# The order of work at the seams between stages in an eight-core float32 block kernel

**Profiler page.** The page is one execution under the profiler, slowest core; times in us unless marked ns, Lnnn a source line. Parts: engine busy times, 40 slices in busy tenths (PEclk is TensorE's granted clock), DMA queues, the critical chain, the costliest instruction groups (busy, mean ns, idle before and its releaser), DMA issues.

```text
span 717.0 us, 12042 instructions; the slowest of 8 cores (713.1 to 717.5 us)
## 1 busy us (share of the span) xinstructions
PE 620.4 (87%) x4566; PEld 552.5 (77%) x4566; DVE 523.0 (73%) x1278; ACT 328.6 (46%) x694; POOL 91.8 (13%) x137
## 2 busy tenths in 40 slices
PE   9899999999999999988998999999998896332314
PEld 8899999888888689978998999999997763110101
DVE  2889997999999853267649888877887955567344
ACT  3754413476766771055547555545548461201001
POOL 2020120000000100001201111111000113242351
PEclk9999999999999999999999999999999999555555
DMA  8767766333334565655545999998874567999995
GB/s 231 233 201 206 243 205 229 142 133 124 109 111 151 177 192 162 190 176 176 149 135 154 309 301 296 316 290 275 275 225 128 161 226 242 320 338 339 330 336 212
DMA packets 39288, 156.82 MB, mean 219 GB/s; under 512 B 4864, under 2 KB 5216, under 8 KB 35520
## 3 DMA queue, kind: packets, MB, share of 16 engines
q1 hardware_dynamic: 26688, 96.22, 43.7%
q0 software_dynamic: 12544, 59.85, 25.7%
HBM read 154.87 MB, written 0.13 MB: 216 GB/s over the span
## 4 chain that ended last, share of the span: by engine, by line
PE 68%; DMA 16%; DVE 6%; ACT 4%; POOL 3%; issue 2%; SPq 1%; POOLq 0%; DVEq 0%; ACTq 0%
PE bank L454 13%; PE bank L429 11%; DMA arena<-in_experts,arena 9%; PE bank L422 7%; PE bank L423 7%; PE bank L424 7%; PE bank L431 5%; DMA ring_raw<-in_stream 5%; PE bank L715 3%; DMA arena<-in_late 2%; PE bank L608 2%; DVE ring_lo L1674 2%; PE bank L643 1%; ACT ring_hi L1210 1%; POOL arena L1187 1%
## 5 line engine op out<-in xcount | busy, mean ns | idle before, releaser
L1674 DVE TENSOR_TENSOR ring_lo<-ring_raw,ring_hi 128x1024 fp32r<-128x1024 f32 x132 | 160.5, 1221 | 55.5 <-ACT ring_hi L1210 55.2
L1210 ACT ACTIVATE ring_hi<-ring_raw 128x1024 fp32r<-128x1024 f32 x132 | 138.3, 1055 | 101.5 <-DMA ring_raw<-in_stream 60.3
L429 PE MATMUL bank<-operand_parts,ring_hi 128*128 128x416 f32 x416 | 129.2, 372 | 4.5 <-DVE operand_parts L1940 2.4
L454 PE MATMUL bank<-arena,ring_raw 128*128 128x208 f32 (+1 forms) x592 | 114.5, 347 | 1.0 <-DVE arena L1740 0.6
L454 PEld LDWEIGHTS bank<-arena,ring_raw 128*128 128x128 f32 x592 | 103.5, 190 | 8.7 <-issue 5.0
L431 PE MATMUL bank<-operand_parts,ring_lo 128*128 128x208 f32 x416 | 108.1, 260 | 0.0
L1765 DVE SCALAR_TENSOR_TENSOR arena<-arena 128x256 f32<-128x256 f32 x240 | 99.9, 477 | 1.5 <-ACT arena L1299 0.9
L1052 PE MATMUL bank<-arena 128*32 128x256 f32 x256 | 28.8, 623 | 67.2 <-DVE arena L2306 67.1
L429 PEld LDWEIGHTS bank<-operand_parts,ring_hi 128*128 128x128 f32 x416 | 78.9, 190 | 6.2 <-DVE ring_lo L1674 2.7
L431 PEld LDWEIGHTS bank<-operand_parts,ring_lo 128*128 128x128 f32 x416 | 80.2, 193 | 0.1
L422 PE MATMUL bank<-operand_parts,ring_hi 128*128 128x256 f32 (+1 forms) x272 | 78.5, 289 | 0.7 <-DVE ring_lo L1674 0.6
(11 more groups left out here) (345 smaller groups left out, 1081.2 us busy)
## 6 DMA issues: line engine op xcount, KB each, us to landing
ring_raw<-in_stream SPq DMA_DIRECT2D x179, 512.0 KB, 4.8
arena<-in_late POOLq DMA_DIRECT2D x32, 512.0 KB, 8.1
arena<-in_bias POOLq DMA_DIRECT2D x4, 768.0 KB, 7.4
arena<-in_memT SPq DMA_DIRECT2D x2, 512.0 KB, 7.7
arena<-in_xT SPq DMA_DIRECT2D x2, 512.0 KB, 13.6
arena<-in_w POOLq DMA_DIRECT2D x2, 512.0 KB, 9.2
arena<-in_memT POOLq DMA_DIRECT2D x1, 1024.0 KB, 7.0
arena<-in_x POOLq DMA_DIRECT2D x1, 832.0 KB, 6.0
```

The lines of the kernel that those rows point to most:

```text
L429: pe.matmul(bank[b][:, 0:2 * N], w_hi[:, slot, c0], own_parts[:, c, :, :].rearrange("p a n -> p (a n)"), start=c == 0, stop=False, skip_gr ...
L454: m = pe.matmul(bank[b][:, 0:n], raw[:, u % RING, c * P:(c + 1) * P], columns[:, c, :], start=c == 0, stop=c == KC - 1)
L1210: act.activation(w_hi[:, slot, :], raw[:, slot, :], ACT.Copy).then_inc(hi_ready, 1)
L1674: dve.tensor_tensor(w_lo[:, slot, :], raw[:, slot, :], w_hi[:, slot, :].bitcast(F32), ALU.subtract).then_inc(lo_ready, 1)
```

**Timings so far.**

| what | value |
|---|---|
| time, median of 3 runs | 721.31 us (720.98 to 801.75) |
| profiled execution's own time | 719.68 us |
| span of the slowest core in it | 717.5 us (all cores: 713.1 to 717.5) |
| PE busy | 620.4 us, 87% |
| PE weight loads busy | 552.5 us, 77% |
| DVE busy | 523.0 us, 73% |
| ACT busy | 328.6 us, 46% |
| share of the chain that ended last | PE 68%, DMA 16%, DVE 6%, ACT 4% |

**Reference program.**

```python
def first_block(x, mem, ...):                      # DEPTH = 1
    h = rms_norm(x, norm_mix_g)
    # inside: y = sigmoid(g_conv) * conv_out + sigmoid(g_attn) * nsa_out;  return y @ w_out
    x = x + hybrid_mixer(h, w_in, ..., conv_pw_w, ..., w_out, rel_bias)
    h = rms_norm(x, norm_x_g)
    x = x + cross_attention(h, mem, xq_w, xkv_w, xo_w)
    h = rms_norm(x, norm_ffn_g)
    x = x + swiglu(h, ffn_in_w, ffn_out_w)
    return rms_norm(x, final_norm_g)

def second_block(x, ...):
    h = rms_norm_2(x, norm1_g)
    u_a, v_a, q, k, v = split(h @ w_in)             # v_a is the kernel's "va"; k and v are k2, v2
    a_out = spatial_gating(gelu(u_a), gelu(v_a), ...)
    b_out = dilated_attention(rope(q), rope(k), v)
    x = x + concat(rms_norm_2(a_out), rms_norm_2(b_out)) @ w_out
    x = x + peer(rms_norm_2(x, norm2_g), w_query, sub_keys, expert_u, expert_v)
    return rms_norm_2(x, final_norm_g)
```

**Change tried.**

- `pwout` stage: ScalarE's copy of a y chunk stands in front of the high part of a ring unit that it stood behind; on VectorE, the low parts of the last units move behind the last y chunk.
- Seam to the queries (`O_X`): VectorE does one unit's low part in front of the bank sums instead of two, and the others between the sums (`ahead`); ScalarE does the third unit's high part in the middle of its operand work, and the fourth one's in front of the norm's square root.
- Seam to k2 (`O_2`): the low parts of k2's second and third units go between the bank sums.
- Second block: both square sums go in front of `own_selected` on VectorE; on TensorE the row statistics and the first two of va's four units go in front of `own_rows`.

```diff
--- before.py
+++ after.py
@@ -865,6 +865,16 @@
                 own_row_unit(U["k2"], j, 4, O_2)
 
 
+            pe.wait_ge(col_summed, SUMMED["ffn"])
+            take(7, "row_stats")
+            pe.matmul(bank[7][:, 0:2 * TT], ones[:], ident[:, 0:2 * TT], start=True, stop=True)
+            for k in range(2):
+                for t in range(TT):
+                    m = pe.matmul(bank[7][0:ROWS[t], k * TT + t:k * TT + t + 1], col_sums[:, k, TILES[t]], ones[:, 0:1], start=True, stop=True)
+            m.then_inc(row_stats, 1)
+            take(0, "va")
+            for j in range(2):
+                own_row_unit(U["va"], j, 0, tiles=1)
             emptied(pe, ("ffn", 3))
             take(3, "own_rows")
             for c in range(KC):
@@ -873,13 +883,6 @@
                     pe.wait_ge(own_columns, 1)
                 m = pe.matmul(bank[3][j * OWN:(j + 1) * OWN, k * P:(k + 1) * P], own_sum[:, c, :], ident[:], start=True, stop=True)
             m.then_inc(own_turned, 1)
-            pe.wait_ge(col_summed, SUMMED["ffn"])
-            take(7, "row_stats")
-            pe.matmul(bank[7][:, 0:2 * TT], ones[:], ident[:, 0:2 * TT], start=True, stop=True)
-            for k in range(2):
-                for t in range(TT):
-                    m = pe.matmul(bank[7][0:ROWS[t], k * TT + t:k * TT + t + 1], col_sums[:, k, TILES[t]], ones[:, 0:1], start=True, stop=True)
-            m.then_inc(row_stats, 1)
 
             def own_columns_of(name, b):
 
@@ -903,8 +906,7 @@
             pe.wait_ge(col_std, 2)
             take(7, "own_scale")
             pe.matmul(bank[7][:, 0:3], pick, pcol, start=True, stop=True).then_inc(scale_spread, 1)
-            take(0, "va")
-            for j in range(4):
+            for j in range(2, 4):
                 own_row_unit(U["va"], j, 0, tiles=1)
             own_columns_of("ua", 7)
 
@@ -1442,14 +1444,16 @@
 
             copy_rows("xv1", U["xv1"], [vx[:, t, 512:1024] for t in range(TT)])
             for i, (kind, n) in enumerate(PWOUT):
-                hi_to(U["pwout"] + i + RING)
                 if kind == 1 and n + 2 < KC or i == 1 or i == 2:
                     k = n + 2 if kind == 1 else i - 1
                     act.wait_ge(y_sum, k + 1)
                     act.activation(mixing[:, k, :], mixed_in[:, k, :], ACT.Copy, scale=side(FIRST_HALF)).then_inc(y_kept, 1)
-
-            def summed_operand(name, gain):
+                hi_to(U["pwout"] + i + RING)
+
+            def summed_operand(name, gain, ahead=0):
                 for b in range(4):
+                    if b == 2:
+                        hi_to(ahead)
                     emptied(act, (name, b))
                     for c in (2 * b, 2 * b + 1):
                         act.activation(own_hi[:, c, :], xc[:, c, :], ACT.Copy, scale=cols[:, gain, c:c + 1]).then_inc(opnd_hi, 1)
@@ -1482,9 +1486,10 @@
                     dst = h_hi if h == 0 else own_hi
                     act.activation(dst[:, c, 0:N], bank[(4 if h else 2) + k][:, 0:N], ACT.Copy).then_inc(opnd_hi, 1)
 
-            hi_to(U["xq"] + RING - 1)
-            summed_operand("wout", G_X)
+            hi_to(U["xq"] + RING - 2)
+            summed_operand("wout", G_X, U["xq"] + RING - 1)
             sqrt_ahead()
+            hi_to(U["xq"] + RING)
             own_column_norm(2)
             table_ahead(ACT.Exp)
             q0, o0 = U["xq"] + RING + 1, U["xo"] + RING + 1
@@ -1918,8 +1923,8 @@
             mixed_chunk(2)
             mixed_rest(1)
             for n in range(6):
-                lo_to(pwout_unit(1, n) + RING)
                 if n + 3 < KC:
+                    lo_to(pwout_unit(1, n) + RING)
                     mixed_chunk(n + 3)
                 mixed_rest(n + 2)
 
@@ -1940,16 +1945,20 @@
                 dve.scalar_tensor_tensor(own_lo[:, c, :], source, cols[:, gain, c:c + 1], own_hi[:, c, :].bitcast(F32),
                                          ALU.mult, ALU.subtract).then_inc(opnd_ready, 1)
 
-            def summed_rest(landed_bank, k, gain, before=xc):
+            def summed_rest(landed_bank, k, gain, before=xc, ahead=(0, 0, 0, 0)):
                 def add(b):
                     landed_in(landed_bank, b, FIRST_USE[k])
                     dve.tensor_tensor(pair_of(xc, b), pair_of(before, b), bank_pair(b), ALU.add).then_inc(bank_free[b], 1)
 
                 for b in range(4):
                     add(b)
+                    if k == O_X:
+                        lo_to(FIRST_USE[k] + ahead[b])
                     if b:
                         for c in (2 * b - 2, 2 * b - 1):
                             operand_lo(k, gain, c, xc[:, c, :])
+                        if k == O_2:
+                            lo_to(FIRST_USE[k] + ahead[b])
                 for c in (6, 7):
                     operand_lo(k, gain, c, xc[:, c, :])
 
@@ -1960,12 +1969,12 @@
                     after(dve.tensor_tensor(v[:, 0:count, :], v[:, 0:count, :], v[:, count:2 * count, :], ALU.add))
                 dve.tensor_tensor(dst, v[:, 0, :], v[:, 1, :], ALU.add).then_inc(col_summed, 1)
 
-            lo_to(U["xq"] + RING - 2)
+            lo_to(U["xq"] + 1)
             dve.wait_ge(residual_in, 16)
-            summed_rest(wout_bank, O_X, G_X, residual_x)
+            summed_rest(wout_bank, O_X, G_X, residual_x, (2, 2, 2, 3))
             for half in range(2):
                 square_sums(half + 1, col_sums[:, half, :], col_squares[:, 4 * half:4 * half + 4, :], 4)
-            lo_to(U["xq"] + RING - 1)
+            lo_to(U["xq"] + RING)
             emptied(dve, ("norm", N_X))
             after(dve.reciprocal(std[:, 0:N], std[:, 0:N]))
             lo_to(U["xq"] + 1 + RING)
@@ -2085,7 +2094,7 @@
             ffn_gate(u, 1, f, n0[3] + 1 + f // 2)
             hidden_rest(1, hid_hi, hid_ready, FC)
             lo_to(u + 1 + RING)
-            summed_rest(ffn_bank, O_2, G_BOTH)
+            summed_rest(ffn_bank, O_2, G_BOTH, ahead=(0, 2, 0, 3))
 
             def own_selected():
 
@@ -2104,9 +2113,9 @@
 
             ahead(-1)
             square_sums(SQUARED["ffn"] - 1, col_sums[:, 0, :], col_squares, KC)
+            square_sums(SQUARED["ffn"], col_sums[:, 1, :], gained_squares, KC)
             ahead(0)
             own_selected()
-            square_sums(SQUARED["ffn"], col_sums[:, 1, :], gained_squares, KC)
             ahead(1)
             dve.wait_ge(own_turned, 1)
             dve.tensor_copy(own_part, bank[3][:, 0:2 * P]).then_inc(bank_free[3], 1)
```

**After the run.** Change in run time: +0.61%.

The changed kernel took 726.65 us (median of 12 runs) against 721.96 us for the kernel before: ratio 1.0061, 95% interval [1.0043, 1.0078], so about 4.4 us slower. (The ratio compares fast runs alone, without those in which the cores of one die show a lower granted clock and take longer.) The profiled execution of it took 726.87 us, with spans from 713.7 to 724.1 us over the cores, where in the one profiled before they ran from 713.1 to 717.5. In these two executions the fastest core moved by 0.6 us only and the slowest by 6.6, but the one before was unusually even. Over all runs in which the cores are on record the medians of each run's fastest and slowest core were 714.2 and 724.4 us with the change (12 runs) and 710.0 and 718.4 for the kernel before in a later session, in which it was 1.3 us faster (31 runs): the whole field moved, not only its slow end.

The account below looks back on a forecast made before the run. The prediction took TensorE to bound the kernel up to about 590 us. Its terms, 0.7 + 1.4 - 0.5 = 1.6 us, took 721.3 to 719.7 us, in a range of 716.8 to 722.0 us.

Parts of the forecast that it names:

- The step on VectorE and the own rows: Second block: VectorE copies the own rows at about 566 instead of 564.1, so v2 starts perhaps 0.5 us later.
- two waits of 1.9 and 1.7 us: TensorE's waits at L512 and L878, second seam: both go, but nearly all of it comes back.
- everything behind hangs on v2's start: Second block: v2 starts no earlier, perhaps 0.5 us later, and all work after it follows that start.
- The first seam's 2.1 us: From the y chunks to the query scores: 0.7 plus 1.4 us saved, some 2 us reaching the end.
- The 0.7 us in front of the last y chunk: First seam: this wait goes, with ScalarE's copy ahead of the unit it waited for; 0.7 us counted.
- a wait behind the second unit: First query operand: ScalarE still waits for the second unit's transfer, so the 2.0 us wait mostly stays.
- The 1.9 us for the fourth query unit: Wait at L429 for its late low part: now in time, but query evictions let only about 1.4 us count.

Follow-up runs that it names:

- the first seams alone: Changed kernel with the second block's order put back; y chunks and the seams to the queries and k2 stay changed: 719.97 us, ratio 0.9993 [0.9973, 1.0012].

**Why the prediction was wrong.**

The prediction gave 719.7 us, a small gain, in a range of 716.8 to 722.0. The measured 726.65 us lies outside it, on the slower side.

**The main cause, which the prediction did not have.** Late transfers of query weights (512 KB each, issued by GpSimd in two batches of four, once q2 and once ua is projected) slow the transfers of v2's third and fourth units, and the new order of the second block brought both batches forward against these. On the mean of the cores the first batch's lead over the low part that frees the last unit's slot grew from 0.7 to 1.5 us, the second batch came 4.2 us behind that low part instead of 7.0, and the way from the low part to the unit's use grew from 7.9 to 10.2 us; on the slowest core the transfer took 11.48 us. ScalarE waits for these units in program order ahead of its copy of the turned keys, so TensorE stood for up to 4.0 us in front of the second scores (no such wait on one core), and v2 took 15.4 us to its last block instead of 12.5. With the late transfers held until v2 had landed and nothing else changed, the same kernel went from a ratio of 1.0061 [1.0043, 1.0078] to 0.9975 [0.9941, 1.0009]; the same hold in the kernel before gave 0.9991 [0.9951, 1.0032]. With the second block's order alone changed the ratio was 1.0049 [1.0022, 1.0076], with it alone put back 0.9993 [0.9973, 1.0012].

**Why the late transfers came sooner against the others.** Before, TensorE went from the own rows through a wait of 1.7 us and the row statistics to q2's projection: 5.7 us from the own rows' start to q2's last matmul. After, the statistics are already done, and it is 3.0 us. VectorE's way from the own rows to the low parts, which frees the ring's slots, shortened less (7.4 to 5.4 us). The second batch follows ua's projection, and with two of va's four units already done TensorE comes to that sooner too. The removed wait was real; what it had held back was a load, and the prediction asked only what stands behind it on TensorE.

**What the wait costs beyond itself.** Around its wait of 3.6 us in front of the second scores, TensorE of the slowest core was busy 1.44 of the 5 us from 580 to 585, and the granted clock of the next 5 us was 0.67, part of it at 1.2 GHz instead of 2.4 GHz (view of windows, columns as in the last section):

```profile
580.00:585.00 5.00, 1.44 (x13) 0.79 (x15) 2.10 (x3) 4.59 (x8) 0.00 (x0) 0.99 0.98 316
585.00:590.00 5.00, 5.00 (x27) 2.87 (x18) 2.68 (x8) 3.42 (x7) 0.00 (x0) 0.67 0.42 171
```

From the start of the second scores to v2's last block it took 7.3 us on the mean, where it had taken 6.4.

**The step on VectorE and the own rows held.** The prediction said that the own rows, behind va's second unit, would make v2 start about 0.5 us later although two waits of 1.9 and 1.7 us go. Measured from k2's start, v2 began after 29.6 us instead of 29.1. VectorE's copy of the own rows began 1.6 us later behind k2's start (it had been put at 1.9). The prediction then said that everything behind hangs on v2's start. That was the failing step: from there on the transfers set the pace, not the start, and they cost 2.9 us that its sum did not have. It had taken v2's units as being there when VectorE came to them, although the trace before already had a core on which ScalarE waited 2.85 us for the last of them.

**The first seam's 2.1 us (0.7 for the last y chunk, 1.4 of the 1.9 us for the fourth query unit) was wrong: 0.1 us came.** From the start of y's work to the query scores it took 53.8 us instead of 53.9.

- The 0.7 us in front of the last y chunk went (on some cores 2 to 3 us), and that chunk started 1.4 us sooner against the start of the stage. But ScalarE makes the first query operand only behind the high part of the third query unit, whose slot is freed by the last but one y chunk. The gap between the last y chunk's matmuls and the first query grew from about 1.5 to 3.4 us. The prediction took it for a wait behind the second unit that would shift with the rest. With the third unit's high part moved out of the way, in a kernel with the first seams' changes alone, the gap fell from 3.3 to 1.9 us and the scores came 1.4 us sooner.
- The 1.9 us for the fourth query unit went as well, but the low parts now stand between the operands, and the first two query units took 6.6 us to the norm instead of 5.7; behind it TensorE waits 1.4 us in front of the scores, where it had waited 0.3. The prediction had let 1.4 of the 1.9 us through.

**The size.** Of 4.4 us timed, the traces give 2.9 us on the mean from v2's start to its last block and 0.5 us ahead of v2. The metric is that of the slowest core, and in one execution the transfers hit the cores unequally (TensorE's wait in front of the second scores was 0 to 4.0 us). Over many runs this evens out: with the second block's order alone changed, the median of each run's mean core rose by 2.9 us, of its slowest core by 3.4 and of its fastest by 2.3. So there most of the loss is one that all cores share, and little of it is spread.

**What stays open.** The holds keep both batches of late transfers out of the way, so they show that these together cost the time. Which part of it is the first batch's lead and which the second batch's earlier issue is open. A lead of -0.2, -0.1, 0.7, 1.5 and 2.1 us went with 6.9, 7.4, 7.9, 10.2 and 11.3 us from the low part to the unit's use, but the last two are also the only ones with the second batch at 4.2 us. No run changed one of the two alone, or held one batch only.

The Trainium skill, "DMA: Bandwidth & Descriptors", section "Queues, rings and completion order", says that each DMA engine takes turns between the queues that have work for it, a packet at a time. The traces agree with that: with both queues at work a ring unit took 9.5 us and a late one 11.8 on one core (medians), so neither was served to its end first, and with the late ones held the median of the ring units in this stretch was 4.0 to 4.2 us.

**What to carry to other kernels.**

Before taking away a wait, ask what the waiting engine would trigger next: here it was the release of spaces into which another queue loads 2 MB at a time, and these loads then shared the DMA engines with the two units that everything waits for. When work is moved out of the way of a strictly ordered engine, look for what still stands in front of it; a call that is already covered by an earlier loop moves nothing. And compare all cores over all runs: one execution of each kernel suggested that only the slow cores had moved, and the runs together showed that all had. A change can also cost the mean core something that the slowest core's time does not show, as 1.3 us with the first seams alone.

**What was not expected of the hardware.**

A 512 KB ring transfer of v2's last two units took 3.3 to 6.1 us with the late transfers held, 4.0 to 10.2 us in the kernel before, and up to 13.20 us with the new order of the second block. A shift in issue of 0.8 to 1.4 us for the first batch of late transfers and of 2.9 us for the second went with that. The granted clock took part in it. q2's 64 matmuls, the work that releases the late transfers, spanned 3.2 us on all cores with the first seams alone and 1.7 us on all cores with the second block's order alone. The view of windows of core 3 in each (us; PE, weight loads, DVE, ACT and POOL busy; granted clock; DMA share; GB/s) has that stretch at 1.2 GHz in the first and at 2.4 GHz in the second:

```profile
562.00:565.40 3.40, 3.40 (x66) 3.07 (x65) 2.09 (x6) 2.71 (x5) 0.00 (x0) 0.50 0.54 154
```

```profile
562.80:564.50 1.70, 1.70 (x72) 1.69 (x64) 0.89 (x5) 0.61 (x2) 0.00 (x0) 1.00 0.05 14
```

In the first TensorE had waited 3.2 and 1.7 us shortly before, in the second 1.3 us. The kernel before shows both levels in one execution: on cores 2 and 7 q2's matmuls spanned 1.7 us and the first late transfer led by 1.7 us, on the six others they spanned 2.2 to 3.2 us and it led by 0.0 to 1.1. So in these traces the late transfers came forward twice: by the waits themselves, and by the clock of what followed.
